# Recurrent stage as a pipeline over chunks, with the updates of the sample states beside their products

### What is the reference?

```python
# xn @ w_in gives q, k (scaled), v, o and the gates; b is the running sum of log-sigmoid forget gates
def _mlstm_chunk(carry, xs):
    c0, n0, m0 = carry
    q, k, v, ig, lf = xs
    b = jnp.cumsum(lf, axis=-1)
    d = jnp.where(causal, b[..., :, None] - b[..., None, :] + ig[..., None, :], -jnp.inf)
    g = b + m0[..., None]
    m = jnp.maximum(g, jnp.max(d, axis=-1))
    w_inter = jnp.exp(g - m)
    s = jnp.exp(d - m[..., None]) * jnp.einsum('bhtk,bhsk->bhts', q, k)
    num = w_inter[..., None] * jnp.einsum('bhtk,bhvk->bhtv', q, c0) + jnp.einsum('bhts,bhsv->bhtv', s, v)
    den = w_inter * jnp.einsum('bhtk,bhk->bht', q, n0) + jnp.sum(s, axis=-1)
    h = num / jnp.maximum(jnp.abs(den), jnp.exp(-m))[..., None]
    m_last = m[..., -1]
    w_state = jnp.exp(g[..., -1] - m_last)
    w_rows = jnp.exp(b[..., -1:] - b + ig - m_last[..., None])
    c_new = w_state[..., None, None] * c0 + jnp.einsum('bhs,bhsv,bhsk->bhvk', w_rows, v, k)
    n_new = w_state[..., None] * n0 + jnp.einsum('bhs,bhsk->bhk', w_rows, k)
    return (c_new, n_new, m_last), h
# the chunks of a stream are scanned in order; then
h = _rmsnorm(h, g_head).reshape(B, S, M_V) * jax.nn.sigmoid(o)
return h @ w_out, carry
```

### What does the change do?

Scores get PSUM banks that no longer hold other parts of a chunk: the state products and the state sums now share banks 0 and 1, keys are turned into bank 6, and all small results share bank 7. The outputs tile HN is doubled, and the outputs of chunk i-1 are turned after the state sums of chunk i, ahead of the scores of chunk i+1. The waits follow these places. VectorE gates the outputs of chunk i-1 in the pass of chunk i, and ScalarE scales a chunk's outputs after the next chunk's exponentials. For the ninth tile, the update of a pair of states follows five pairs behind its product in the same loop (LAG), in one PSUM bank, with keys KWB in a tile of their own; the last factors and the gating of this tile come after all updates. The turning of the start values n (N0R) is moved behind the first scores.

```diff
-        B_KN, B_COL, B_R, B_S, B_NUM, B_DEN, B_N = 0, 1, 2, 3, 4, 6, 7
+        B_KN, B_R, B_S, B_NUM, B_SMALL = 6, 2, 3, 4, 7
+        X_N, X_COL, X_CTN = 64, 128, 256
+        LAG = 5
...
-            def turns(i):
+            def turn_keys(i):
                 if i:
-                    pe.wait_ge(l_isb, i)
+                    pe.wait_ge(l_kn, i)
                 for h in range(MH):
-                    pe.transpose(PS[:, B_KN, h * P:(h + 1) * P], k(h, i), ident)
-                pe.transpose(PS[:, B_COL, 0:P], ROWS[:, tile(i)], ident).then_inc(l_tr, 1)
+                    mm = pe.transpose(PS[:, B_KN, h * P:(h + 1) * P], k(h, i), ident)
+                mm.then_inc(l_tr, 1)
+
+            def turn_rows(i):
+                if i:
+                    pe.wait_ge(l_den, i)
+                else:
+                    pe.wait_ge(n_cp, 1)
+                pe.transpose(PS[:, B_SMALL, X_COL:X_COL + P], ROWS[:, tile(i)], ident).then_inc(l_ctr, 1)
 
             def scores(i):
                 if i:
-                    pe.wait_ge(l_ct, i)
+                    pe.wait_ge(l_rm, i)
                 for h in range(MH):
                     mm = pe.matmul(PS[:, B_R, h * P:(h + 1) * P], CST[0:MH, C_SELH + h * P:C_SELH + (h + 1) * P],
                                    RR[:, tile(i)], start=True, stop=True)
                 mm.then_inc(l_rbc, 1)
+                if i:
+                    pe.wait_ge(l_wt, i)
                 for h in range(MH):
                     mm = pe.matmul(PS[:, B_S, h * P:(h + 1) * P], k(h, i), q(h, i), start=True, stop=True)
                 mm.then_inc(l_st, 1)
 
+            def inter(i):
+                pe.wait_ge(l_col, i + 1)
+                if i:
+                    pe.wait_ge(l_ct, i)
+                else:
+                    pe.wait_ge(l_zero, 1)
+                for h in range(MH):
+                    pe.matmul(PS[:, h // 2, (h % 2) * DV:(h % 2 + 1) * DV], q(h, i), CT[:, h, :], start=True, stop=True)
+                    mm = pe.matmul(PS[:, B_SMALL, 4 + h:5 + h], q(h, i), CTN[:, h:h + 1], start=True, stop=True)
+                mm.then_inc(l_inter, 1)
+
             def intra(i):
                 pe.wait_ge(l_wt, i + 1)
                 pe.wait_ge(v_landed[i % 2], 16 * (i // 2 + 1))
-                if i:
-                    pe.wait_ge(l_out, i)
-                else:
+                if i == 0:
                     pe.wait_ge(n_cp, 2)
+                if i >= 2:
+                    pe.wait_ge(l_out, i - 1)
                 for h in range(MH):
                     pe.matmul(PS[:, B_NUM + h // 2, (h % 2) * DV:(h % 2 + 1) * DV], WT[:, h, :], VN[i % 2][:, h, :],
                               start=True, stop=True)
-                    mm = pe.matmul(PS[:, B_DEN, h:h + 1], WT[:, h, :], ones[:, 0:1], start=True, stop=True)
-                return mm
+                    mm = pe.matmul(PS[:, B_SMALL, h:h + 1], WT[:, h, :], ones[:, 0:1], start=True, stop=True)
+                mm.then_inc(l_num, 1)
+
+            def key_sums(i):
+                pe.wait_ge(l_kw, i + 1)
+                for h in range(MH):
+                    mm = pe.matmul(PS[:, B_SMALL, X_N + h:X_N + h + 1], KW[:, h, :], ones[:, 0:1], start=True, stop=True)
+                mm.then_inc(l_n, 1)
+
+            def state_sums(i):
+                pe.wait_ge(l_isb, i + 1)
+                for h in range(MH):
+                    mm = pe.matmul(PS[:, h // 2, (h % 2) * DV:(h % 2 + 1) * DV], KW[:, h, :], VN[i % 2][:, h, :],
+                                   start=True, stop=True)
+                mm.then_inc(l_cup, 1)
 
             def outputs(i):
+                pe.wait_ge(l_hn, min(i + 2, NT))
                 pe.wait_ge(l_sc, i + 1)
                 for m in range(KT):
-                    mm = pe.transpose(PS[:, B_NUM + m // 4, (m % 4) * P:(m % 4 + 1) * P], HN[:, m // 2, (m % 2) * P:(m % 2 + 1) * P], ident)
+                    mm = pe.transpose(PS[:, B_NUM + m // 4, (m % 4) * P:(m % 4 + 1) * P], HN[i % 2][:, m // 2, (m % 2) * P:(m % 2 + 1) * P], ident)
                 mm.then_inc(l_ht, 1)
 
 
...
+            turn_keys(0)
+            turn_rows(0)
             scores(0)
+            pe.wait_ge(c_landed, 16)
+            pe.transpose(PS[:, B_NUM + 1, 0:NBH], N0R[:, :], CST[0:NBH, C_ID:C_ID + NBH]).then_inc(n_tr, 1)
             for i in range(NSAM):
-                pe.wait_ge(l_kn, i + 1)
-                pe.wait_ge(l_col, i + 1)
-                if i == 0:
-                    pe.wait_ge(l_zero, 1)
-                    pe.wait_ge(n_cp, 2)
-                else:
-                    pe.wait_ge(l_hn, i)
-                for h in range(MH):
-                    pe.matmul(PS[:, h // 2, (h % 2) * DV:(h % 2 + 1) * DV], q(h, i), CT[:, h, :], start=True, stop=True)
-                    mm = pe.matmul(PS[:, B_DEN, 4 + h:5 + h], q(h, i), CTN[:, h:h + 1], start=True, stop=True)
-                mm.then_inc(l_inter, 1)
-                intra(i).then_inc(l_num, 1)
-                pe.wait_ge(l_kw, i + 1)
-                for h in range(MH):
-                    pe.matmul(PS[:, 2 + h // 2, (h % 2) * DV:(h % 2 + 1) * DV], KW[:, h, :], VN[i % 2][:, h, :],
-                              start=True, stop=True)
-                    mm = pe.matmul(PS[:, B_N, h:h + 1], KW[:, h, :], ones[:, 0:1], start=True, stop=True)
-                mm.then_inc(l_cup, 1)
-                turns(i + 1)
+                inter(i)
+                intra(i)
+                turn_keys(i + 1)
+                turn_rows(i + 1)
+                key_sums(i)
+                state_sums(i)
+                if i:
+                    outputs(i - 1)
                 scores(i + 1)
-                outputs(i)
-
-
-            pe.wait_ge(l_out, NSAM)
+
+
+            i = NSAM
+            pe.wait_ge(l_ct, i)
             for j in range(2):
                 for h in range(2):
                     for v in range(2):
-                        pe.transpose(PS[:, 4 + j, (2 * h + v) * P:(2 * h + v + 1) * P], CT[:, 2 * j + h, v * P:(v + 1) * P], ident)
-            pe.transpose(PS[0:MH, B_DEN, 256:256 + P], CTN[:, :], ident).then_inc(pc_tr, 1)
-
-
-            i = NSAM
-            pe.wait_ge(pc_cp, 1)
-            intra(i).then_inc(l_num, 1)
-            pe.wait_ge(l_kn, i + 1)
-            pe.wait_ge(l_col, i + 1)
+                        pe.transpose(PS[:, j, (2 * h + v) * P:(2 * h + v + 1) * P], CT[:, 2 * j + h, v * P:(v + 1) * P], ident)
+            pe.transpose(PS[0:MH, B_SMALL, X_CTN:X_CTN + P], CTN[:, :], ident).then_inc(pc_tr, 1)
+            pe.wait_ge(l_sc, i)
+            for m in range(KT):
+                mm = pe.transpose(PS[:, B_NUM + m // 4, (m % 4) * P:(m % 4 + 1) * P], HN[1][:, m // 2, (m % 2) * P:(m % 2 + 1) * P], ident)
+            mm.then_inc(l_ht, 1)
...
+            def state_updates(g):
+
+                pe.wait_ge(c_kw, g + 1)
+                if g:
+                    pe.wait_ge(c_new, g)
+                for n in (2 * g, 2 * g + 1):
+                    for v in range(2):
+                        h = n // NB
+                        mm = pe.matmul(PS[:, B_KN, (n % 2) * DV + v * DK:(n % 2) * DV + (v + 1) * DK],
+                                       VN[i % 2][:, h, v * P:(v + 1) * P], KWB[g % 2][:, n % 2, :], start=True, stop=True)
+                mm.then_inc(c_up, 1)
+
+            pe.wait_ge(l_wt, i + 1)
+            turn_states(0)
+            pe.wait_ge(pc_cp, 1)
+            pe.wait_ge(l_out, i)
+            intra(i)
...
+                if g >= LAG:
+                    state_updates(g - LAG)
+
+            pe.transpose(PS[:, B_SMALL, X_COL:X_COL + P], ident, ident).then_inc(l_inter, 1)
+            for g in range(NBH // 2 - LAG, NBH // 2):
+                state_updates(g)
 
             pe.wait_ge(l_wb, 1)
             pe.wait_ge(l_hn, i + 1)
             pe.wait_ge(l_isb, i + 1)
             for h in range(MH):
                 pe.matmul(PS[0:NB, 0, h * DK:(h + 1) * DK], WB[:, h, :], KN[:, h, :], start=True, stop=True)
-            pe.matmul(PS[0:NB, B_DEN, 0:MH], CST[:, C_SELL:C_SELL + NB], COL[:, CI:CI + MH], start=True, stop=True).then_inc(n_tr, 1)
-            for g in range(NBH // 2):
-                if g == NBH // 4:
-                    outputs(i)
-                pe.wait_ge(c_kw, g + 1)
-                if g >= 2:
-                    pe.wait_ge(c_new, g - 1)
-                for n in (2 * g, 2 * g + 1):
-                    for v in range(2):
-                        h = n // NB
-                        mm = pe.matmul(PS[:, 2 + g % 2, (n % 2) * DV + v * DK:(n % 2) * DV + (v + 1) * DK],
-                                       VN[i % 2][:, h, v * P:(v + 1) * P], KWB[g % 2][:, n % 2, :], start=True, stop=True)
-                mm.then_inc(c_up, 1)
+            pe.matmul(PS[0:NB, B_SMALL, 0:MH], CST[:, C_SELL:C_SELL + NB], COL[:, CI:CI + MH], start=True, stop=True).then_inc(n_tr, 1)
+            outputs(i)
...
             for i in range(NSAM):
                 state_part(i)
+                keys(i + 1)
                 sums(i)
```

(178 more changed lines are left out.)

### Where does the old version spend its time?

One profiled execution on the slowest core, in us unless ns is written; L12 is line 12 of the kernel. 1 busy time (PEld: TensorE's weight loads), 2 busy tenths in 40 slices (PEclk: granted clock), 3 DMA queues, 4 the chain that ended last, 5 costly groups with the idle time before them and its releaser, 6 DMA issues.

```text
span 3312.7 us, 45400 instructions
## 1 busy us (share of the span) xinstructions
PE 3094.8 (93%) x18477; PEld 2933.6 (89%) x18477; DVE 1244.5 (38%) x1551; ACT 708.6 (21%) x1212; POOL 951.1 (29%) x509
## 2 busy tenths in 40 slices
PE   6999988889999999998899978878989999999998
PEld 6999877879999999998799955656969999999998
DVE  4100254343333333334431047855253333333335
ACT  4111343241000000002210047744140000000003
POOL 2333100323333333333232322110433333333331
PEclk8999887999999999999999979999989999999999
DMA  4122301301111111111212321037211111111111
GB/s 156 39 80 60 96 29 36 114 26 45 39 43 44 38 44 40 42 44 38 78 47 83 92 79 39 14 114 256 96 30 40 45 38 44 41 41 44 38 45 64
DMA packets 237697, 200.92 MB, mean 61 GB/s; under 512 B 8545, under 2 KB 202494, under 8 KB 237074
## 3 DMA queue, kind: packets, MB, share of 16 engines
q1 hardware_dynamic: 194402, 147.93, 14.3%
q10 hardware_dynamic: 43184, 51.46, 4.6%
HBM read 166.30 MB, written 33.06 MB: 60 GB/s over the span
## 4 chain that ended last, share of the span: by engine, by line
PE 84%; DVE 7%; ACT 3%; issue 3%; ACTq 1%; DMA 1%; DVEq 1%; POOL 0%; POOLq 0%; SPq 0%
PE PS L1664 24%; PE PS L1668 24%; PE PS L1670 24%; PE PS L1101 1%; DVE XLO L2125 1%; DVE P L1321 1%; PE PS L1055 1%; PE PS L1135 1%; DVE F L2132 1%; PE PS L523 1%; PE PS L1760 1%; DVE F L2136 1%; PE PS L500 1%; PE PS L1085 1%; ACT P L1210 1%
## 5 line engine op out<-in xcount | busy, mean ns | idle before, releaser
L1664 PE MATMUL PS<-XHI,WHI 128*128 128x384 f32 x3672 | 850.0, 339 | 77.5 <-DVE XLO L2125 44.7
L1602 POOL TENSOR_TENSOR WHI<-WRAW,ZERO 128x1024 fp32r<-128x1024 f32 x197 | 373.5, 1896 | 1792.5 <-PE PS L1664 1738.2
L1668 PE MATMUL PS<-XLO,WHI 128*128 128x384 f32 x3672 | 841.0, 337 | 0.0
L1670 PE MATMUL PS<-XHI,WLO 128*128 128x384 f32 x3672 | 840.5, 336 | 0.0
L1664 PEld LDWEIGHTS PS<-XHI,WHI 128*128 128x128 f32 x3672 | 655.9, 190 | 98.9 <-issue 64.3
L1668 PEld LDWEIGHTS PS<-XLO,WHI 128*128 128x128 f32 x3672 | 661.1, 189 | 0.0
L1670 PEld LDWEIGHTS PS<-XHI,WLO 128*128 128x128 f32 x3672 | 661.0, 190 | 0.0
L1604 POOL TENSOR_TENSOR WLO<-WRAW,WHI 128x1024 fp32r<-128x1024 f32 x197 | 489.7, 2486 | 30.4 <-issue 6.9
L2203 DVE TENSOR_TENSOR F<-F,PS 128x1152 f32<-128x1152 f32 x176 | 238.2, 1354 | 278.3 <-PE PS L1670 278.3
L1988 ACT ACTIVATE HHI<-HF 128x1152 fp32r<-128x1152 f32 x44 | 51.4, 1169 | 990.4 <-DVEq L2184 990.4
L1664 PE MATMUL PS<-HHI,WHI 128*128 128x384 f32 x1056 | 244.2, 339 | 5.3 <-DVE HLO L2186 5.3
(11 more groups left out here) (301 smaller groups left out, 2456.6 us busy)
## 6 DMA issues: line engine op xcount, KB each, us to landing
WRAW<-in_ffn_w_in_dram SPq DMA_DIRECT2D x88, 512.0 KB, 3.8
WRAW<-in_ffn_w_out_dram SPq DMA_DIRECT2D x44, 512.0 KB, 3.6
KC<-in_cache_k_dram SPq DMA_DIRECT2D x16, 1024.0 KB, 10.4
VC<-in_cache_v_dram SPq DMA_DIRECT2D x16, 1024.0 KB, 6.9
WRAW<-in_mlstm_w_in_dram SPq DMA_DIRECT2D x24, 512.0 KB, 3.9
xs_scratch<-F ACTq DMA_DIRECT2D x2, 4608.0 KB, 12.7
F<-xs_scratch ACTq DMA_DIRECT2D x2, 4608.0 KB, 13.9
WRAW<-in_kv_w_dram SPq DMA_DIRECT2D x16, 512.0 KB, 3.9
```

The source lines that it names most:

```text
L1602: pool.tensor_tensor(WHI[par][:, :, :], WRAW[par][:, :, :], bc(bc(ZERO[:, 0], KT), P), ALU.add)
L1664: mm = pe.matmul(out[:, c, :], wh, rhs_hi[:, chunk(c)], start=first, stop=False)
L1668: pe.matmul(out[:, c, :], wh, rhs_lo[:, chunk(c)], start=False, stop=False)
L1670: mm = pe.matmul(out[:, c, :], wl, rhs_hi[:, chunk(c)], start=False, stop=last)
```

### How fast was the old version?

| | |
|---|---|
| time, median of 3 runs | 3312.23 us (3311.97 to 3322.31) |
| profiled execution: time / span | 3314.61 us / 3312.7 us |
| TensorE busy (matmuls) | 3094.8 us, 93% of the span |
| VectorE busy | 1244.5 us, 38% |
| ScalarE busy | 708.6 us, 21% |
| GpSimd busy | 951.1 us, 29% |
| mean granted TensorE clock | 0.961 |

### What happened to the run time?

Faster: a run takes 0.7% less time than it did.

The changed kernel took 3291.13 us (median of four runs, 3287.26 to 3299.39), where the kernel before took 3312.41 us beside it: a ratio of 0.993, 95% interval 0.9918 to 0.9943. That is 21 us faster.

The account below looks back on a forecast made before the run. The recurrent stage was taken as bound by a round trip through TensorE, VectorE and ScalarE, not one engine. Savings of 27 us (chunks) and 3 us (start), less 2 us (sample part), gave 28 us less: 3284 us, range 3268 to 3303.

Parts of the forecast that it names:

- the earlier scores: Recurrent chunks: next chunk's scores, with turned outputs, fill the time in which VectorE makes the new state.
- Bound by a round trip: Recurrent chunks: TensorE, VectorE and ScalarE wait in turn, 16.97 us a chunk; after gaps of 1.60 and 0.97 us matmuls run half speed.
- Thirteen us for a chunk: Recurrent chunks: about 11.3 us of TensorE work plus about 1.5 us of waiting; seven repeats save about 27 us.
- Three us at the start: Start of the recurrent stage: no longer waits for N0R, 3 us less.
- the lower clock for the steady chunks: Recurrent chunks: waits keep TensorE slow, period near 16.5 us; with late stores costing 15 us, 3320 us; slower overall 0.04.
- Two us lost in the ninth tile: Sample part: updates beside state products, but stores behind the last factors; gains nothing, perhaps loses 2 us.
- the stores: End of the sample part: all eight, about 4.2 MB, follow the last factors and take 15 to 18 us after a further 5 us.
- the last update, which was to come some 15 us earlier: Sample part: updates move beside the state products, whose 16 pairs had 26 us alone; last one some 15 us earlier.

### Why was the prediction right, and where its steps missed?

**What made the kernel faster.** The outputs of a chunk are turned one chunk later, so that TensorE no longer stands still for their squares, the power and the scaling. With this one part undone and everything else kept, a chunk took 16.96 us and the kernel 1.0022 times the time of before; with it, a chunk takes 11.95 us and the whole 0.993 times. The prediction (28 us less, 3284 us, range 3268 to 3303) named this mechanism, beside the earlier scores, and the time of 3291 us lies inside. Its terms were off in both directions and partly made up for each other; that it came within 7 us is in part luck. In the traces the seven steps from the first to the eighth new state save 29.3 us (118.80 to 89.49), the start loses 6.1 and the ninth tile 7.5, where 27 and 3 saved and 2 lost were predicted.

**Bound by a round trip, with the clock falling in its gaps: right.** The prediction held that the chunks wait for a round trip through three engines and not for one engine's work, and that TensorE runs at half speed after each wait. Before, TensorE was busy 14.43 of 17 us in a chunk at a granted clock of 0.80; now it is busy 68.99 of 70 us at 1.00, that is 2.4 GHz. The clock was part of the gain, as the prediction had it. The Trainium skill, "TensorE: Matmul & The Clock Gate", section "What's actually happening", says that "the default state is throttled, and activity releases the throttle"; the steady chunks agree (1.00 with 99% busy), the first two do not (0.50 with 34.00 of 34.00 us busy).

**Thirteen us for a chunk: right in kind, mis-sized.** The prediction had a chunk at 13.0 us: 11.3 us of TensorE's work and 1.5 us of waiting. In the steady chunks 11.95 us were measured, of which TensorE is busy 11.8, and the wait for the weights is 0.18 us. Seven steps at that rate would save 35 us and not 27 (27.8 by the prediction's own figures); the trace's 29.3 us are less because the low clock still covers its first step, which took 17.8 us.

**Three us at the start: wrong.** The prediction had the start save 3 us, as it no longer waits for the start values n. The first product with the state began 1.5 us earlier, but TensorE then ran at the lower level (0.50, 1.2 GHz) from 376 to 410 us, with 34.00 us busy of 34.00, and the first new state came 6.6 us later than before. The prediction feared the lower clock for the steady chunks, where it did not come, and not here. With five matmuls of 512 columns added ahead of the first turnings the level stayed at 1.00 in the one trace taken, and the eighth state came 12.6 us sooner. The low stretch lasted until about 410 us in this trace, and until 396 and 392 us in the traces of two kernels with the same start. The same page of the Trainium skill, section "What's actually happening", calls the number of slow matmuls at a start "run-variable"; these three traces agree.

**Two us lost in the ninth tile: too small, by a failed step.** The prediction had the ninth tile perhaps lose 2 us. It lost 7.5 us in this trace: 81.8 us from the eighth new state to the copy that splits the gated outputs (XHI) became 89.3. The prediction was right on the stores: all eight wait for the last factors, start 3 us after the last update and land within 16.3 us. It failed on the last update, which was to come some 15 us earlier: counted from the eighth state it came 6.6 us earlier (69.2 us, 75.8 before). Two losses stand there. On the way to the end of the product loop TensorE ran at a granted 0.50 for 10 us, where three other traces with the same loop show 0.93 to 0.95; the way took 49.9 us, some 4.6 more than their 45.1 to 45.4. And the last five updates, one bank and one engine at a time, take about 3.10 us each at the lower clock, after a gap of 4.70 us, where an update of the old order takes 1.2 us at the full clock. Two of those three traces have the late stores too; they pass 84.9 and 84.7 us from the eighth state to the copy, so without the low clock in the loop the loss is some 3 us. With the factors moved ahead of the last updates, so that the stores go out beside them, the tail from the end of the product loop to the copy fell from 39.4 to 25.6 us.

**What the sum hid.** With the ninth tile put back in its old order and everything else as changed, the kernel took 3273.61 us, 0.9873 (0.9852 to 0.9895) of the time of before: nearly twice the gain of the whole change. That kernel also takes 9 us less from the eighth new state to the end of the product loop than the kernel before, which the prediction did not count, and the new order of the ninth tile, above all its late stores, spends this and more. Between the two kernels lie 17.5 us by their medians and 17.7 us by the part of the traces behind the eighth new state (71.6 and 89.3 us). That these agree is partly chance: with the 84.8 us of the two other traces the part is 13 us, close to the 13.8 us that the early factors gave.

### What carries over to other kernels?

Where an in-order engine must turn a result that has a long way through other engines, delay that turning by one pass and double its tile; here, moving the next scores ahead of the wait without that delay only moved the wait. A merged loop is not free if what it pushes back is the last producer of large stores: look first at when the stores can start. Split a change of several parts by running one part alone, since a gain in the sum can hide a part that costs most of it.

### What did the hardware show?

TensorE stayed at the lower level for 34 us with no idle time in the trace (118 matmul records, 34.00 us busy, granted clock 0.50), and rose at about 410 us; in the kernel before it rose at about 381.5 us in the same kind of work, after some 6 us. Which of the work lets it rise is left open; that wide matmuls ahead of the first turnings kept it from falling was seen in one trace. The eight stores of 512 KB took 16.3 us from the first issue until the copy that waited for them began, with no other large transfer beside them (4.22 MB moved from 555 to 576 us).
